# Layer norms tile by tile with variance instructions, weight and bias behind the transposes, and the matmuls around them in token halves

## The diff under test

The mean and variance come from `bn_stats` and `bn_aggr` on VectorE, and ScalarE gives the root alone. The normalised tile, without weight and bias, is transposed; weight and bias are applied per channel when the transposed tile leaves PSUM, half of it by VectorE and half by ScalarE. The rows of `X` get their weight and bias later, off that path. Each tile has its own two PSUM banks for the transposes, and the first slot behind a norm runs in two halves of 128 tokens. The last down slots (two in layer 0, three in layer 1) are done for the first tile and then for the second. The root-mean-square norms are treated likewise: gain and shift go behind the transposes, and GpSimd modulates the rows ahead of the experts.

```diff
+        def transpose_tile_pe(pe, n, t, src, ready):
+
+            pe.wait_ge(S(ready[0]), ready[1])
+            for k in range(KT):
+                m = pe.transpose(ps[:, turned_bank(n, t) + k // 4, (k % 4) * P:(k % 4 + 1) * P],
+                                 src[:, t, k * P:(k + 1) * P], ident)
+                if k % 4 == 3:
+                    m.then_inc(S("xt_ps"), 1)
...
+        def transpose_tile_dve(v, n, t):
+            v.wait_ge(S("xt_ps"), 4 * n + 2 * t + 1)
+            src = ps[:, turned_bank(n, t), :].rearrange("p (k q) -> p k q", k=4)
+            to = XT[:, 0:4, t * P:(t + 1) * P]
...
+            w, b = turned_scale(n)
+            for k in range(4):
+                ins = nc.vector.tensor_scalar(to[:, k, :], src[:, k, :], w[:, k:k + 1], b[:, k:k + 1], ALU.mult, ALU.add)
+            ins.then_inc(S("xt_low"), 1)
+
+        def transpose_tile_act(act, n, t):
+            act.wait_ge(S("xt_ps"), 4 * n + 2 * t + 2)
...
+            for k in range(4):
+                ins = nc.scalar.activation(to[:, k, :], src[:, k, :], ACT.Identity, scale=w[:, 4 + k:5 + k], bias=b[:, 4 + k:5 + k])
+            ins.then_inc(S("xt_high"), 1)
...
+        def project_first_pe(pe, l, t):
+
+            base = AT["in", l, 0]
+            need_turned(pe, 2 * l, t)
+            need_slot(pe, base)
+            w = slot(base).rearrange("p (k n) -> p k n", k=KT)
+            for g in range(2):
+                for j in range(2):
+                    for k in range(KT):
+                        m = pe.matmul(ps[:, proj_bank(g), j * T + t * P:j * T + (t + 1) * P],
+                                      w[:, k, (2 * g + j) * P:(2 * g + j + 1) * P], XT[:, k, t * P:(t + 1) * P],
+                                      start=k == 0, stop=k == KT - 1)
...
+        def layer_norm_tile_dve(v, n, t, b0, ready, L):
+
+            mv, d, r = ln_stats(t)
+            v.wait_ge(S(ready[0]), ready[1])
             L(nc.vector.scalar_tensor_tensor(out=X[:, t, :], in0=X[:, t, :], scalar=ALPHA, in1=bank(b0 + 2 * t, 2),
-                                             op0=ALU.mult, op1=ALU.add, accum_out=s))
...
+                                             op0=ALU.mult, op1=ALU.add))
+            for h in range(2):
+                L(nc.vector.bn_stats(BNS[:, 6 * h:6 * h + 6], X[:, t, 512 * h:512 * (h + 1)]))
+            nc.vector.bn_aggr(mv, BNS).then_inc(S("ln_var"), 1)
             v.wait_ge(S("ln_std"), 2 * n + t + 1)
...
+            L(nc.vector.reciprocal(r, d))
+            nc.vector.tensor_scalar(X[:, t, :], X[:, t, :], mv[:, 0:1], r, ALU.subtract,
+                                    ALU.mult).then_inc(S("x_tile" if t == 0 else "x_ready"), 1)
...
+        def layer_norm_weigh_dve(v, n, t, L):
+            v.wait_ge(S("x_tile" if t == 0 else "x_ready"), n + 1)
+            L(nc.vector.tensor_tensor(X[:, t, :], X[:, t, :], LNW, ALU.mult))
+            nc.vector.tensor_tensor(X[:, t, :], X[:, t, :], LNB, ALU.add).then_inc(S("x_done"), 1)
...
+        def layer_norm_act(act, n, t):
+            mv, d, r = ln_stats(t)
+            act.wait_ge(S("ln_var"), 2 * n + t + 1)
+            nc.scalar.activation(d, mv[:, 1:2], ACT.Sqrt, bias=cst("ln_eps")).then_inc(S("ln_std"), 1)
...
+        HELD = ((4, 5), (3, 4, 5))
...
         def ffn_pe(pe, l):
...
+            for s in range(HELD[l][0]):
+                for t in range(NT):
+                    m = ffn_down_pe(pe, l, s, t)
+                m.then_inc(S("down_ready"), 1)
+            for s in HELD[l]:
+                m = ffn_down_pe(pe, l, s, 0)
+            m.then_inc(S("down_ready"), 1)
+            for s in HELD[l][:-1]:
+                ffn_down_pe(pe, l, s, 1).then_inc(S("down_ready"), 1)
+            if l + 1 < DEPTH:
+                transpose_tile_pe(pe, 2 * l + 2, 0, X, ("x_tile", 2 * l + 2))
+            ffn_down_pe(pe, l, HELD[l][-1], 1).then_inc(S("down_ready"), 1)
...
+        def modulated_pool(pool, t):
...
+            nc.gpsimd.tensor_tensor(HF[:, t, :], HF[:, t, :], MOD[:, 4, :], ALU.mult).then_inc(S("h_rows"), 1)
+            pool.wait_ge(S("h_rows"), 2 * t + 1)
+            nc.gpsimd.tensor_tensor(HF[:, t, :], HF[:, t, :], MOD[:, 3, :], ALU.add).then_inc(S("h_rows"), 1)
...
@@ block.tensor
+                for t in range(NT):
+                    transpose_tile_pe(pe, 2 * l + 1, t, X, (("x_tile", "x_ready")[t], 2 * l + 1))
+                    ffn_first_pe(pe, l, t)
                 ffn_pe(pe, l)
-            transpose_x_pe(pe, 4, HF, (("h_tile", 1), ("h_ready", 1)))
-            project2_pe(pe, (0, 1))
+            for t in range(NT):
+                transpose_tile_pe(pe, 4, t, HF, (("h_tile", "h_ready")[t], 1))
+                project2_first_pe(pe, t)
+            project2_pe(pe, (1,))
...
@@ block.vector
-                layer_norm_dve(v, 2 * l, 0, ("mix_ready", 2 * l + 1), L)
-                transpose_x_dve(v, 2 * l + 1)
+                for t in range(NT):
+                    layer_norm_tile_dve(v, 2 * l, t, 0, ("mix_ready", 2 * l + t + 1), L)
+                    transpose_tile_dve(v, 2 * l + 1, t)
+                for t in range(NT):
+                    layer_norm_end_dve(v, 2 * l, t, L)
                 ffn_dve(v, l, I, L)
-                layer_norm_dve(v, 2 * l + 1, 4, ("down_ready", 7 * l + 6), L)
-            for t in range(NT):
-                modulated_dve(v, 0, t, L)
+                for t in range(NT):
+                    layer_norm_tile_dve(v, 2 * l + 1, t, 4, ("down_ready", 7 * l + (HELD[l][0] + 1 if t == 0 else 7)), L)
+                    if l + 1 < DEPTH:
+                        transpose_tile_dve(v, 2 * l + 2, t)
+                    else:
+                        v.wait_ge(S("ln_loaded"), 32 * 2 * DEPTH)
+                        layer_norm_weigh_dve(v, 2 * l + 1, t, L)
+                        normalised_dve(v, 0, t, L)
+                        transpose_tile_dve(v, 4, t)
```

More of the change, by code:

```diff
@@ L191, in program @@
         LNW, LNB = view(SB, 0, [D]), view(SB, D, [D])
-        SQ = view(SB, 2 * D, [D])
+        MODC = COND[:, 0:6 * KT]
+        LNC = COND[:, 6 * KT:14 * KT].rearrange("p (n a k) -> p n a k", n=4, a=2)
+        GMC = COND[:, 14 * KT:16 * KT].rearrange("p (n k) -> p n k", n=2)
         arrived = [S(f"slot_arrived{b}") for b in range(RING)]
@@ L249, in norm_params @@
             if n % 2:
-                sp.wait_ge(S("x_ready"), n)
+                sp.wait_ge(S("x_done"), 2 * n)
             else:
@@ L299, in transpose_x_dve, with turned_bank @@
[L299 to L303, removed]
+                        sp.dma_start(GAIN, dram["gains"][1:2, :].broadcast_to([P, D])).then_inc(S("gain_loaded"), 16)
+        def turned_bank(n, t):
+            return ((0, 4, 0, 4, 0, 1)[n]) + 2 * t
@@ new lines, in transpose_tile_pe, with turned_scale @@
+        def transpose_tile_pe(pe, n, t, src, ready):
[5 more added lines that the diff above has]
+                    m.then_inc(S("xt_ps"), 1)
+        def turned_scale(n):
+            if n in (1, 2, 3):
+                return LNC[:, n - 1, 0, :], LNC[:, n - 1, 1, :]
+            return GMC[:, n - 4, :], MODC[:, 3 * (n - 4) * KT:(3 * (n - 4) + 1) * KT]
@@ new lines, in transpose_tile_act @@
+        def transpose_tile_act(act, n, t):
+            act.wait_ge(S("xt_ps"), 4 * n + 2 * t + 2)
+            src = ps[:, turned_bank(n, t) + 1, :].rearrange("p (k q) -> p k q", k=4)
+            to = XT[:, 4:8, t * P:(t + 1) * P]
+            if n == 0:
+                nc.scalar.activation(to, src, ACT.Copy).then_inc(S("xt_high"), 1)
+                return
+            if n >= 4:
+                act.wait_ge(S("mod_gain"), 1)
+            else:
+                act.wait_ge(S("start_loaded"), 32)
+            w, b = turned_scale(n)
+            for k in range(4):
+                ins = nc.scalar.activation(to[:, k, :], src[:, k, :], ACT.Identity, scale=w[:, 4 + k:5 + k], bias=b[:, 4 + k:5 + k])
+            ins.then_inc(S("xt_high"), 1)
@@ L306, in proj_bank, with need_turned @@
+        def need_turned(pe, n, t):
+            pe.wait_ge(S("xt_low"), 2 * n + t + 1)
+            pe.wait_ge(S("xt_high"), 2 * n + t + 1)
         def proj_bank(g):
             return g % 4 if g < 13 else g - 9
+        def project_first_pe(pe, l, t):
[9 more added lines that the diff above has]
+                                      start=k == 0, stop=k == KT - 1)
+                if t == NT - 1:
+                    m.then_inc(S("proj_ready"), 1)
@@ L1167, in layer_norm_act @@
[L1167 to L1173, removed]
-        SG = [view(SA, 512 * i, [512]) for i in range(2)]
+                                             op0=ALU.mult, op1=ALU.add))
@@ new lines, in root_table_act, with ffn_gate_up_pe @@
+        def root_table_act(act):
+            nc.scalar.activation(SM[:, 92:93], cst("ln_eps"), ACT.Sqrt)
+        SG = [view(SA, 512 * i, [512]) for i in range(2)]
+        HELD = ((4, 5), (3, 4, 5))
+        def ffn_gate_up_pe(pe, l, f, cols):
+            w = slot(AT["gu", l, f]).rearrange("p (k a n) -> p k a n", k=KT, a=2)
```

(155 more changed lines are left out.)

75 lines of the change are left out of this document (21 added, 54 removed).

## What the kernel has to compute

```python
# first block, two layers
mix = jnp.concatenate([o_gla, o_rwkv, o_nsa], axis=-1) @ w_out[l]
x = _layer_norm(DEEPNORM_ALPHA * x + mix, ln1_w[l], ln1_b[l])
ffn = (jax.nn.silu(x @ ffn_w_gate[l]) * (x @ ffn_w_up[l])) @ ffn_w_down[l]
x = _layer_norm(DEEPNORM_ALPHA * x + ffn, ln2_w[l], ln2_b[l])
# second block
h = rms_norm(x, g_mix[l]) * (1.0 + sc1) + sh1
x = x + gt1 * parallel_mixer(h, ...)
h = rms_norm(x, g_ffn[l]) * (1.0 + sc2) + sh2
x = x + gt2 * moe_ffn(h, ...)
return rms_norm(x, g_final)
```

## Baseline

| | before |
| --- | --- |
| time, median of 3 runs | 2251.78 us (2247.85 to 2255.36) |
| span of the profiled execution | 2246.3 us |
| TensorE busy (matmul) | 2063.2 us, 92% |
| VectorE busy | 605.4 us, 27% |
| ScalarE busy | 308.4 us, 14% |
| mean granted clock of TensorE | 0.951 |
| DMA, from the 22nd of 40 slices on | about 428 GB/s |

### Profiler output for the unedited kernel

How to read it: one execution, slowest core, us unless ns; L and a number is a source line. 1 busy time by engine, 2 the same in 40 slices (tenths; PEclk the granted TensorE clock), 3 DMA queues, 4 the chain that set the end, 5 groups by cost and what they waited for, 6 DMA issues and landing times.

```text
span 2246.3 us, 23822 instructions
## 1 busy us (share of the span) xinstructions
PE 2063.2 (92%) x9726; PEld 1167.4 (52%) x9726; DVE 605.4 (27%) x1176; ACT 308.4 (14%) x675; POOL 54.0 (2%) x64
## 2 busy tenths in 40 slices
PE   8988889998998989997977999999999999999996
PEld 7767568845866758853834333333333333333332
DVE  0467433312167430003444111111111111111112
ACT  0324100001233300001231000000000000000001
POOL 0022000000012000000000000000000000000000
PEclk9979989998979989998976999999999999999999
DMA  7320058854421026444203999999999999999996
GB/s 304 139 110 1 26 218 308 338 224 150 150 76 76 1 92 263 170 162 150 85 0 128 399 427 429 429 427 429 429 429 429 427 429 429 429 428 428 428 429 264
DMA packets 43965, 600.29 MB, mean 267 GB/s; under 512 B 5136, under 2 KB 5312, under 8 KB 8032
## 3 DMA queue, kind: packets, MB, share of 16 engines
q1 hardware_dynamic: 43904, 599.42, 65.1%
HBM read 598.33 MB, written 1.07 MB: 267 GB/s over the span
## 4 chain that ended last, share of the span: by engine, by line
PE 47%; DMA 21%; DVE 6%; ACT 1%; issue 1%; SPq 0%; DVEq 0%; ACTq 0%
DMA ring<-in_stream 21%; PE ps L1719 14%; PE ps L1188 7%; PE ps L1746 4%; PE ps L1201 3%; PE ps L329 3%; PE ps L1701 2%; PE ps L1795 2%; PE ps L1708 2%; PE ps L1340 1%; PE ps L1114 1%; PE ps L343 1%; PE ps L1486 1%; PE ps L730 1%; PE ps L742 0%
## 5 line engine op out<-in xcount | busy, mean ns | idle before, releaser
L1719 PE MATMUL ps<-ring,HT 128*64 128x512 f32 x2176 | 488.5, 599 | 10.4 <-DMA ring<-in_stream 10.4
L1719 PEld LDWEIGHTS ps<-ring,HT 128*64 128x64 f32 x2176 | 147.9, 137 | 325.7 <-issue 277.9
L1188 PE MATMUL ps<-XT,ring 128*128 128x256 f32 x1408 | 308.3, 382 | 2.8 <-DVE XT L302 2.8
L1188 PEld LDWEIGHTS ps<-XT,ring 128*128 128x128 f32 x1408 | 270.0, 192 | 41.0 <-DVE XT L302 3.6
L1746 PE MATMUL ps<-ring,HT 128*64 128x512 f32 x1088 | 247.7, 598 | 33.7 <-DMA ring<-in_stream 32.9
L1746 PEld LDWEIGHTS ps<-ring,HT 128*64 128x64 f32 x1088 | 72.6, 136 | 195.8 <-issue 121.9
L1201 PE MATMUL ps<-ring,HT 128*128 128x512 f32 x352 | 151.4, 592 | 0.0
L329 PE MATMUL ps<-XT,ring 128*128 128x256 f32 x640 | 140.4, 382 | 2.9 <-DVE XT L302 2.9
L329 PEld LDWEIGHTS ps<-XT,ring 128*128 128x128 f32 x640 | 122.7, 192 | 20.4 <-DVE XT L302 3.5
L1853 DVE TENSOR_SCALAR HT<-ps 128x512 f32<-128x512 f32 x34 | 23.5, 692 | 349.2 <-PE ps L1719 349.2
L1201 PEld LDWEIGHTS ps<-ring,HT 128*128 128x128 f32 x352 | 66.9, 190 | 83.3 <-issue 83.2
(11 more groups left out here) (389 smaller groups left out, 1796.7 us busy)
## 6 DMA issues: line engine op xcount, KB each, us to landing
ring<-in_stream SPq DMA_DIRECT2D x278, 2048.0 KB, 14.6
SB<-in_ln SPq DMA_DIRECT2D x8, 512.0 KB, 9.4
SB<-mod_rows SPq DMA_DIRECT2D x1, 3072.0 KB, 10.0
SB<-in_gains SPq DMA_DIRECT2D x3, 512.0 KB, 11.2
CST<-in_const SPq DMA_DIRECT2D x1, 1425.5 KB, 5.6
PAR<-in_layer SPq DMA_DIRECT2D x2, 558.5 KB, 11.0
X<-in_x SPq DMA_DIRECT2D x1, 1024.0 KB, 5.0
HN<-in_head_norm SPq DMA_DIRECT2D x2, 512.0 KB, 11.8
```

The lines of the kernel that those rows point to most:

```text
L1188: m = pe.matmul(ps[:, 2 * a + f % 2, j * T:(j + 1) * T], w[:, k, a, j * P:(j + 1) * P], XT[:, k, :], start=k == 0, stop=k == KT - 1)
L1719: m = pe.matmul(ps[HD * half:HD * (half + 1), a, :], XE[:, 2 * b + k, q * SLOTS_E:(q + 1) * SLOTS_E], w[:, k, a, half, :], start=False, st ...
```

## Measured

Run time went down by 1.6%.

The changed kernel takes 2214.94 us, median of 4 runs (2212.47 to 2222.15), against 2251.1 us of the kernel before in the same runs: a ratio of 0.9841, 95% interval 0.9821 to 0.9862. It is 36 us faster.

What follows compares the result with a forecast made beforehand. TensorE was taken to bound the stretches around the norms, standing idle at each. Savings of 13, 11, 5, 12 and 2 us make 43, less 3 for hand-overs: 2212 us predicted, range 2198 to 2232.

Steps and rivals of the forecast that it cites:

- The sizes of the norms: Savings at the norms: layer 0's first 13 us, behind its downs 11, layer 1's first 5, last 12, start and router 2.
- The half slot: First slot behind a norm, 64 instructions of 128 columns: about 7 us, two halves little more than the whole's 13.8.
- The feared case: Weight loads not overlapping in halves: four split slots 10.6 us more apiece; with unhidden chains 2260 us; slower 0.03.
- Nearly all should reach the end: Expert stage streams weights without rest and starts earlier by the saving, so nearly all 43 us should shorten the kernel.
- gross gain: Savings at all norms and the start together, before hand-overs are taken off: 43 us.
- 3 us for hand-overs: Taken off the 43 us saved, as the part that would not reach the kernel's end.
- a tile's chain: At a norm, per tile: sum 1.22 us, variance instructions 1.2, a root, scaling 0.81; about 4.3 us.
- the prediction's 28.7 us: Old kernel, layer 0: from the downs' end to the next projection's first slot done; forecast to become about 17.5 us.
- two reasons to take them off the path: Weight and bias cost two passes of 1.2 us per tile; layer 0's first norm also waits for the weights' load.

## Afterwards

### Why the prediction came out right in time, and where a step of it failed

**The main cause.** The change is faster because TensorE stands idle far less at the norms. The stretches from the last matmul ahead of a norm to the end of the first slot behind it went from 35.9, 28.7, 28.0 and 34.9 us to 21.1, 17.3, 23.9 and 22.8, which is 42.4 us: TensorE's idle time in them fell from 48.1 to 14.9 us, and its busy time by the other 9.2, at a higher granted clock. The norm ahead of the router gave 1.6 more; 7.8 us were given back in the gate-up slots of layer 1. That leaves 36, as measured (2251.1 to 2214.94 us). Three parts carry it, each shown by putting it back alone: with the first slots over all 256 tokens the kernel took 2236.4 us (21 us more), with only the last down slot done tile by tile 2229.3 us (14 more; its four runs lie between 2219.7 and 2232.7, the two stretches behind the downs grew by 6.6 and 7.1, of which 7.3 is idle time and most of the rest a lower clock), with weight and bias ahead of the transposes 2227.4 us (12.5 more). The three sum to more than the gain, as each was put back with the others in place.

**The sizes of the norms: right within 2 us each.** The prediction gave the norms 13 us (mixers of layer 0), 11 (downs of layer 0), 5 (mixers of layer 1) and 12 (the last, with its root-mean-square norm), and 2 us for the start and the router's norm. Measured were 14.8, 11.4, 4.1, 12.1, and 1.8 (0.2 and 1.6). The half slot was taken at 7 us and took 7.3 to 7.4 at full clock; a whole slot at full clock takes 13.8 us, so the two halves cost under 1 us more. The feared case, weight loads that don't overlap in the halves, did not come; its 2260 us also holds a loss at unhidden chains that the prediction did not price.

**"Nearly all should reach the end": this step failed for 7.8 us.** The expert stage did start that much earlier and kept its length, 1038.5 us in both kernels; the loss came ahead of it. The prediction walked the norms and passed over a line of the change that has nothing to do with them: the transposition of the modulation column in layer 1 moved from behind the first gate-up slot to behind the second. The queue that issues all loads waits for that column, stores it, waits for the store, and only then issues a 3 MB load and the next slots. So the fourth gate-up slot was issued at 822.8 us and arrived at 837.1, 5.8 us after TensorE wanted it; between 831 and 845 us the granted clock was 0.76, and most of the rest of the 7.8 us went there. With this one move undone the store was issued at 803.9 us instead of 819.0, the stretch took 213.8 us as it had before the change, and the kernel 2207.7 us. The Trainium skill, "DMA: Bandwidth & Descriptors", section "Anatomy of one DMA — SWDGE (gpsimd) path", says that waits on semaphores happen in the issuing sequencer and not in the DMA engines. That section is about DMAs issued by GpSimd; the trace of SyncE's queue agrees with it, as the queue issued nothing between 779.8 and 819.0 us and everything behind the wait came late. The prediction's gross gain was 43 us where 44.2 came, which is its mechanism borne out. That it also came within 3 us of the measured time is partly luck: it took off 3 us for hand-overs, and 7.8 were lost at something else.

**The variance instructions did not shorten the chain.** The prediction took 4.3 us for a tile's chain, and from the start of the sum to the end of the scaling it took 4.30. The exact match is luck: the variance instructions took 1.67 us where 1.2 was put, and the root with its hand-overs 0.56 where about 1.1 was left for it. And the old chain, with its square on ScalarE, took 4.16 us behind the mixers of layer 1 (802.02 to 806.18), where the table of the root was already loaded, and 5.25 behind the downs of layer 0, where it held a table load of 1.28 us; the changed kernel loads that table ahead of time. No run puts the square back alone, so this rests on the lengths of the chains; by them, what shortens the norms is what stands behind the chain and what hides it.

**Where weight and bias mattered.** The prediction named two reasons to take them off the path, two passes for each tile and the late load in layer 0. Put back, they cost 13.7 us at the norm with the late load, where VectorE waited 10.0 us for it, 2.0 at the mixers' norm of layer 1 and nothing behind the downs of layer 0: with the chains hidden, it was mostly the load.

**The clock belongs to the sum.** TensorE's clock has two levels, 1.2 and 2.4 GHz. In the kernel before every one of the four stretches had a mean granted clock of 0.71 to 0.76; behind the idle time the first slot took 2 us longer (15.8 us instead of 13.8), and the prediction's 28.7 us included that. In the changed kernel two of the four, behind the mixers and behind the downs of layer 0, stay at 1.00. Behind the mixers of layer 1 it is 0.86: the waits are as short as behind those of layer 0, but the first half slot took 10.3 us and not 7.4, as much as the difference between 23.9 and 21.1 us and more than the 0.9 us by which this norm fell short of the prediction. Why the clock fell behind one and not the other stays open. With the first slots over all tokens the four stretches grew by 25 us, where 12 to 20 were expected with half clock at the upper end; 19.6 us of it was idle time and the rest longer busy time, at a clock of 0.78 to 0.82 in all four.

### What to carry to other kernels

Where a serial chain stands between two stages of matmuls, splitting the work on both sides by tiles hides it: finish one tile's last matmuls early, start the next stage on that tile, and keep only the eviction between. Price the split by the rate of the narrow matmuls in the trace and not by one instruction's duration (275 ns each here, but one started every 0.11 us). And go through every line that a change moves, also those beside its purpose: one wait in the queue that issues all loads, moved by one slot, gave back over a sixth of the gain.

### What the runs showed of the hardware that was not expected

Scale and bias by channel make an eviction from PSUM dearer than a copy. The groups of VectorE (L313) and ScalarE (L329, L330) on tile XT between 500 and 545 us, first of the changed kernel, whose operands are per-partition columns, then of the kernel with weight and bias on the path, whose operands are constants (shape and count, busy us, mean ns, idle):

```profile
L313 DVE TENSOR_SCALAR XT<-ps,COND 128x128 f32<-128x128 f32 x8 | 2.7, 405 | 6.3 <-PE ps L293 6.3
L329 ACT ACTIVATE XT<-ps,COND 128x128 f32<-128x128 f32 x8 | 3.0, 456 | 9.3 <-PE ps L293 9.3
```

```profile
L313 DVE TENSOR_SCALAR XT<-ps 128x128 f32<-128x128 f32 x8 | 1.8, 284 | 1.5 <-PE ps L293 1.5
L330 ACT ACTIVATE XT<-ps 128x128 f32<-128x128 f32 x8 | 1.6, 283 | 9.5 <-PE ps L293 9.5
```

405 against 284 ns on VectorE, 456 against 283 on ScalarE (where the function differs as well, Identity and Copy); TensorE's wait for an eviction is 1.64 us with columns and 0.92 without. The Trainium skill, "ScalarE: Activation LUTs", section "What ACT_TABLE_LOAD costs", gives about 93 ns for each such column operand. Two of them would add 186 ns, an estimate from that figure, near the 173 ns measured here.

The store of the modulation (24 KB) took 1.5 us until the queue went on in three of the profiles and 3.1 to 3.4 us in the other three (3.40 in the changed kernel, 1.47 with the turn put back). With the first slots over all 256 tokens, where it took 1.5 us, the wait for the fourth gate-up slot was 3.9 us and not 5.8. What decides between the two was not tried.
